# RG-LRU gates on quarters of TensorE, with the low-rank product between their two halves, in a hybrid decoder layer

**Profiler page.** How to read it: one execution, slowest core, us unless ns; L and a number is a source line. 1 busy time by engine, 2 the same in 40 slices (tenths; PEclk the granted TensorE clock), 3 DMA queues, 4 the chain that set the end, 5 groups by cost and what they waited for, 6 DMA issues and landing times. The chain is left out here.

```text
span 2429.3 us, 36690 instructions
## 1 busy us (share of the span) xinstructions
PE 2380.0 (98%) x15020; PEld 2323.5 (96%) x15020; DVE 1071.6 (44%) x1728; ACT 487.1 (20%) x686; POOL 472.0 (19%) x205
## 2 busy tenths in 40 slices
PE   7999999999999999999999999999999999999998
PEld 7999999999999989899898999889999999999998
DVE  6444434344443663454633424345433443433345
ACT  4222221212220241411310202222111111111111
POOL 2444434434440000000000000012211121221111
PEclk9999999999999999999988999999999999999998
DMA  4554444445441554556557384931110101111112
GB/s 155 208 208 178 169 179 190 160 160 207 167 169 73 206 188 160 204 212 224 215 209 282 132 299 180 344 130 36 52 52 35 52 35 52 35 52 44 43 35 74
DMA packets 88481, 352.42 MB, mean 145 GB/s; under 512 B 7872, under 2 KB 15440, under 8 KB 78160
## 3 DMA queue, kind: packets, MB, share of 16 engines
q1 hardware_dynamic: 88112, 351.07, 39.4%
q10 hardware_dynamic: 288, 0.18, 0.0%
HBM read 280.49 MB, written 70.72 MB: 145 GB/s over the span
## 5 line engine op out<-in xcount | busy, mean ns | idle before, releaser
L1710 PE MATMUL ps<-a_hi,w_sb 128*128 128x384 f32 (+1 forms) x2112 | 691.4, 327 | 6.6 <-DVE a_lo L1200 4.6
L1712 PE MATMUL ps<-a_hi,w_sb 128*128 128x384 f32 (+1 forms) x2112 | 689.8, 327 | 0.0
L1711 PE MATMUL ps<-a_lo,w_sb 128*128 128x384 f32 (+1 forms) x2112 | 689.7, 327 | 0.0
L690 POOL TENSOR_TENSOR w_sb<-w_raw,w_sb 128x1024 fp32r<-128x1024 f32 x132 | 318.1, 2419 | 1508.8 <-ACT w_sb L752 1508.8
L1710 PEld LDWEIGHTS ps<-a_hi,w_sb 128*128 128x128 f32 x2112 | 397.6, 188 | 8.3 <-issue 3.6
L1711 PEld LDWEIGHTS ps<-a_lo,w_sb 128*128 128x128 f32 x2112 | 397.7, 188 | 0.0
L1712 PEld LDWEIGHTS ps<-a_hi,w_sb 128*128 128x128 f32 x2112 | 397.6, 188 | 0.0
L1283 DVE SCALAR_TENSOR_TENSOR x<-ps,x 128x384 f32<-128x384 f32 (+1 forms) x528 | 279.3, 534 | 199.5 <-PE ps L1712 199.4
L1269 DVE TENSOR_TENSOR hf<-sil,ps 128x384 f32<-128x384 f32 x132 | 70.3, 533 | 644.7 <-ACT sil L824 644.7
L1710 PE MATMUL ps<-h_hi,w_sb 128*128 128x384 f32 (+1 forms) x1056 | 344.7, 326 | 0.0
L1712 PE MATMUL ps<-h_hi,w_sb 128*128 128x384 f32 (+1 forms) x1056 | 344.2, 326 | 0.0
(11 more groups left out here) (258 smaller groups left out, 2662.8 us busy)
## 6 DMA issues: line engine op xcount, KB each, us to landing
w_sb<-split SPq DMA_DIRECT2D x148, 1024.0 KB, 5.2
split<-st_w SPq DMA_DIRECT2D x60, 1024.0 KB, 4.1
st_raw<-in_mix_tiles SPq DMA_DIRECT2D x60, 512.0 KB, 5.8
w_raw<-in_ffn_gate SPq DMA_DIRECT2D x44, 512.0 KB, 3.5
w_raw<-in_ffn_up SPq DMA_DIRECT2D x44, 512.0 KB, 4.3
w_raw<-in_ffn_down SPq DMA_DIRECT2D x44, 512.0 KB, 4.3
kc<-in_cache_k SPq DMA_DIRECT2D x5, 1024.0 KB, 7.4
kc<-in_cache_v SPq DMA_DIRECT2D x4, 1024.0 KB, 9.2
```

The source lines that it names most:

```text
L690: nc.gpsimd.tensor_tensor(w_lo_sb[:, slot_, :], raw[:, slot_, :], w_hi_sb[:, slot_, :].bitcast(F32), ALU.subtract)\
L1710: nc.tensor.matmul(dst, w_h, x_h, start=start, stop=False)
L1711: nc.tensor.matmul(dst, w_h, x_l, start=False, stop=False)
L1712: return nc.tensor.matmul(dst, w_l, x_h, start=False, stop=stop)
```

**Old kernel.**

| | before |
|---|---|
| median of 3 runs | 2428.7 us (2426.57 to 2429.86) |
| profiled execution: its own time, span | 2431.13 us, 2429.3 us |
| TensorE matmul busy | 2380.0 us (98%) |
| TensorE weight load busy | 2323.5 us (96%) |
| VectorE busy | 1071.6 us (44%) |
| ScalarE busy | 487.1 us (20%) |
| GpSimd busy | 472.0 us (19%) |
| mean granted TensorE clock | 0.989 |

**Computes.**

```python
xc, new_conv = causal_dwconv(xb, conv_buf, p['conv_w'], p['conv_b'])
...
def rglru(xc, h0, w_a, b_a, w_x, b_x, lam):
    xh = xc.reshape(B, T, RG_HEADS, RG_HEAD_DIM)
    r = jax.nn.sigmoid(jnp.einsum('bthi,hij->bthj', xh, w_a) + b_a).reshape(B, T, RG_WIDTH)
    i = jax.nn.sigmoid(jnp.einsum('bthi,hij->bthj', xh, w_x) + b_x).reshape(B, T, RG_WIDTH)
    log_a = -RG_C * jax.nn.softplus(-lam.astype(jnp.float32)) * r.astype(jnp.float32)
    a = jnp.exp(log_a)
    mult = jnp.sqrt(-jnp.expm1(2.0 * log_a))
    u = mult * (i * xc).astype(jnp.float32)
...
z = (a_low @ p['gla_w_a2'] + p['gla_b_a2']).astype(jnp.float32)
log_a = (jax.nn.log_sigmoid(z) / GLA_GATE_NORMALIZER).reshape(B, T, GLA_HEADS, GLA_DK)
```

**Change tried.** Each 128 by 128 gate matmul becomes two of 64 by 64 on the diagonal blocks of the weight tile. Those of the first gate (`R`) write the rows of PSUM that they read from; those of the second gate (`I`) write the other row half, so that a pair of gates `j` and `4 + j` names all four quarters of the array. ScalarE reads the second gate in two activations of 64 partitions each, which write each half back to its own rows: twelve sigmoids for a block in place of eight. The gates are worked in the order 0, 4, 1, 5, 2, 6, 3, 7, and the low-rank product stands after the first four. The turns in the ring of banks follow the new order.

```diff
+GATES = [0, 4, 1, 5, 2, 6, 3, 7]
...
-    for _j in range(8):
+    for _j in GATES[:4]:
         _turn("gate", _n, _j)
     _turn("low", _n)
+    for _j in GATES[4:]:
+        _turn("gate", _n, _j)
     _turn("z", _n, 0)
...
-                for j in range(8):
+                for j in GATES:
                     full_wait(act, "gate", n, j)
-                    dst, bias = ((R, V_BA), (I, V_BX))[j // 4]
-                    ins = nc.scalar.activation(dst[:, j % 4, 0:N], bank("gate", n, j)[:, 0:N], ACT.Sigmoid,
-                                               bias=vec[:, bias + j % 4:bias + j % 4 + 1])
+                    if j < 4:
+                        ins = nc.scalar.activation(R[:, j, 0:N], bank("gate", n, j)[:, 0:N], ACT.Sigmoid, bias=vec[:, V_BA + j:V_BA + j + 1])
+                    else:
+                        for h in range(2):
+                            to, at_ = slice(64 * h, 64 * h + 64), slice(64 - 64 * h, 128 - 64 * h)
+                            ins = nc.scalar.activation(I[to, j - 4, 0:N], bank("gate", n, j)[at_, 0:N], ACT.Sigmoid,
+                                                       bias=vec[to, V_BX + j - 4:V_BX + j - 3])
                     release(ins, "gate", n, j)
...
-            def gates(n):
+            def gates(n, js):
...
-                for j in range(8):
+                for j in js:
                     fill_wait(pe, "gate", n, j)
-                    filled(nc.tensor.matmul(bank("gate", n, j)[:, 0:N], bd[:, j, :], xc[:, j % 4, 0:N], start=True, stop=True), "gate", n, j)
+                    fill_wait(pe, "gate", n, 4 + j)
+                    for g in (j, 4 + j):
+                        for h in range(2):
+                            rows = slice(64 * h, 64 * h + 64)
+                            to = rows if g < 4 else slice(64 - 64 * h, 128 - 64 * h)
+                            ins = nc.tensor.matmul(bank("gate", n, g)[to, 0:N], bd[rows, g, rows], xc[rows, j, 0:N], start=True, stop=True)
+                        filled(ins, "gate", n, g)
...
-                gates(n)
+                gates(n, (0, 1))
                 low_rank(n)
+                gates(n, (2, 3))
```

**Effect.** The kernel needs nearly the same time, 0.25% less.

| | before | with the change |
|---|---|---|
| median of 20 runs | 2426.55 us (2422.65 to 2433.47) | 2421.51 us (2417.63 to 2423.67) |
| ratio, 95% interval | | 0.9975 (0.9968 to 0.9982) |
| profiled execution: its own time, span | 2431.13 us, 2429.3 us | 2419.92 us, 2418.1 us |
| TensorE matmul busy, weight load busy | 2380.0, 2323.5 us | 2367.7, 2308.8 us |
| ScalarE busy | 487.1 us | 493.5 us |

The medians differ by 5.0 us, the ratio stands for about 6 us; the two profiled executions differ by 11.2 us and so overstate the change.

A forecast was written before the change was run, and what follows sets the result against it. TensorE, 98% busy, was taken as the bound: 7.4 us saved at most, less 1.5 and 0.4 bank waits, 0.6 copy waits, 0.6 switches, gives 4.3; 0.4 allowed for sigmoids; forecast 2424.8 us, range 2421.3 to 2428.8.

The forecast's parts named there:

- Do quarters run together?: Gate blocks: four 64 by 64 matmuls take one full matmul's 0.65 us, saving 7.4 us at most over three blocks.
- The time of a block before: First gate block before the change: 16 passes take 5.21 us, 0.326 us each; with quarters a block takes 2.6 us.
- What bounds: Whole kernel: TensorE, busy 98% of the span, sets the end with its stream of matmuls.
- The bank wait of the first block: First gate block: the low-rank product waits for ScalarE to give back the first gate's bank, 1.5 us lost.
- The seams: Gate blocks: some 0.2 us each for second- and third-block bank waits, last gate's wait for the low-rank copy, extra matmul-kind switch.
- Late sigmoids: Gate blocks: twelve sigmoids for eight end about 4 us later, mostly absorbed by VectorE's idle time; 0.4 us comes through.
- the sum itself: Three gate blocks: 7.4 - 1.5 - 0.4 - 0.6 - 0.6 = 4.3 us saved, then 0.4 us allowed for sigmoids.
- The way to slower: Gate blocks: quarters share only in pairs, save nothing; waits, switches, sigmoids add 3 to 6 us, about 2433 us; slower 0.09.

**Why the prediction was right in direction and too small.**

The main cause of the gain: four 64 by 64 gate matmuls run at once on the four quarters of TensorE, and the low-rank product between the two halves covers the time in which ScalarE releases the banks. The three blocks of gates and low-rank product shrink from 28.02 to 24.49 us, in both traces of the change, and a fit over all timed runs puts the change 3.9 us ahead at equal mean clock. With full matmuls in the new order the blocks stayed at 28.00 us; with the same small matmuls on two quarters they took 29.70 us; with four quarters but the low-rank product behind all gates the kernel took 2431.05 us, 4.4 us more than before. Both parts are needed. The rest of the 5 to 6 us goes with a higher mean clock of TensorE, 0.9920 against 0.9908, the cause of which is open.

- **Do quarters run together?** The prediction took this from the state products, small matmuls of 32 by 64 whose 32 passes took 0.63 us. Right: sixteen gate passes took 1.52 us on four quarters and 2.80 us on two. That agrees with the Trainium skill, TensorEngine Tiling (Array Packing), Key Properties, by which different tiles can execute weight loads and matmuls in parallel.
- **The time of a block before.** The 5.21 us that the prediction read for the passes of the first block hold a wait for a bank of about 0.3 us and leave out 0.3 us of the last pass, which the trace shows as the longer first low-rank matmul; the two cancel. The second block, with no such wait, took 4.87 us to the low-rank product, 5.2 us with those 0.3.
- **What bounds.** Right: TensorE, 98% busy, turned what it saved into a shorter kernel.
- **The bank wait of the first block**, forecast at 1.5 us behind the table load: measured 1.45 us.
- **The seams**, the switches and short waits where gate matmuls meet others, a term that was sized too small. The prediction counted 0.6 us in the second block for the bank, the copy of the low-rank result and the switch of matmul kinds; the block gave 1.71 us of its 2.6 us, so the seams took 0.9 us. Some 0.55 us of it lie inside the two halves: from the first quarter pass to the matmul behind them they took 1.55 and 1.60 us, where 1.3 each had been counted, and in the first half the weight load of the low-rank product waits for ScalarE to release a bank. The rest shows as 0.27 us, not 0.17, from a full matmul to the first quarter one, twice, and 0.33 us, not 0.23, between the first two value matmuls. The same page states that changing the tiling mode drains TensorE; the 0.1 us at each of these places agrees with it, though no run here shows a drain as such. The three blocks saved 3.5 us against a forecast of 4.3 us.
- **Late sigmoids.** The four more sigmoids of a block were forecast to cost 0.4 us through VectorE; they cost nothing that the trace shows. TensorE's wait for VectorE's copy of the values fell from 1.2 to 0.5 us over the execution, though VectorE waited 2.08 us for the decay.
- **The step that failed** is the sum itself: it ended at the gate blocks and put the rest of the kernel, TensorE's clock with it, at nothing, without giving a reason. The kernel spends stretches at 1.2 GHz behind groups of short matmuls, and their length differs from one execution to the next: the kernel before ran from 2422.65 to 2433.47 us. With the change the mean clock is 0.9920, with the kernel before 0.9908, worth 2.3 us by the fit. The prediction took a time within 0.2% of before as the likeliest, and at equal clock it is that, 3.9 us or 0.16%; with the clock on top it was 0.25% by the ratio. That 3.9 us is also the forecast gain is in part luck: the seams took 0.8 us more than counted, the late sigmoids 0.4 us less.
- **The level.** The prediction started from 2428.7 us, the median of three runs; twenty runs have it at 2426.55 us. The forecast gain of 3.9 us taken from that is 2422.6 us; 2421.51 us was measured. Of the 3.3 us between the 2424.8 us forecast and 2421.51 us, 2.15 us are this difference of level.
- **The way to slower**, in which quarters share the array only in pairs, was refuted by 1.52 us for sixteen passes; on two quarters alone it is what happens.

Why the clock is higher with the change is open. The half-clock stretch at 951 us stood in one of two traces of the kernel before and in none of two of the change, but also in the one trace each of the kernel with full matmuls in the new order and of the one with small matmuls on two quarters. From 1160 to 1340 us the clock was 0.91 in both traces before, 0.95 and 0.93 with the change, and 0.94 in those two others. By mean clock of the timed runs the kernel with small matmuls on two quarters, which saves no time in its blocks, had 0.9923, the one with full matmuls in the new order 0.9903, and the one with the low-rank product behind all gates, small matmuls too, 0.9896, part of which is its own half-clock stretches in the gate blocks. So the higher mean went neither with the time saved nor plainly with the small matmuls, its effect lies hundreds of microseconds behind them, and twelve runs of each are too few to name a cause.

**What to carry to other kernels.**

Where block-diagonal weights leave half of the array multiplying zeros, give each block its own quarter, and see that neighbours in the stream name all four: on two quarters sixteen passes took 2.80 us, on four 1.52 us. Then look at who empties the banks: ScalarE needed 1.8 us for a pair of gates that TensorE now makes in about 0.8 us (1.52 us for two), so put other TensorE work between the pairs, or the gain turns into a wait, and the wait may be followed by a slower clock, as in two of three blocks with the low-rank product behind all gates. For effects of a few microseconds in thousands, compare runs of equal mean clock, and take the level of the kernel before from more than three runs.

**What the runs showed of the hardware.**

- An idle stretch can cost more than itself. With all eight gates on quarters ahead of the low-rank product, TensorE waited 2.64 us in the first block, and the granted clock was 0.50 from there on for 6.6 us, with low-rank matmuls 0.32 us apart. In the second block waits of 1.30 and 0.92 us were followed by 3.4 us at 0.52; in the third, waits of 1.25 and 0.87 us were not, nor was the wait of 1.45 us in the first block of the change, behind which matmuls ran 0.17 us apart. So the length of one wait alone does not tell. The Trainium skill, TensorE: Matmul & The Clock Gate, Part 1, has the clock depend on how busy the engine has been recently; these places agree with it.
- Two sigmoids of 64 partitions took 1.16 us where one of 128 took 0.58 us: halving the partitions saves ScalarE nothing.
- The mean clock of one execution lay between 0.988 and 0.993 for the kernel before and between 0.991 and 0.994 for the change, and 0.001 of it goes with 1.9 us by the fit.
